# A hybrid decoder layer on eight cores: another order of the input projection's work, and head norms one tile behind instead of two

**Trace summary.** One profiled execution on the slowest core, in us unless ns is written; L12 is line 12 of the kernel. 1 busy time (PEld: TensorE's weight loads), 2 busy tenths in 40 slices (PEclk: granted clock), 3 DMA queues, 4 the chain that ended last, 5 costly groups with the idle time before them and its releaser, 6 DMA issues.

```text
span 601.3 us, 10091 instructions; the slowest of 8 cores (592.6 to 601.3 us)
## 1 busy us (share of the span) xinstructions
PE 464.9 (77%) x3613; PEld 234.2 (39%) x3613; DVE 269.9 (45%) x600; ACT 383.2 (64%) x489; POOL 234.0 (39%) x208
## 2 busy tenths in 40 slices
PE   1559359779699997886676797888789797888875
PEld 0113124243253473332243354444445454445431
DVE  3474376986763002223423436355453544534422
ACT  3276476588284326778777496677768786787830
POOL 4024544565397710000205326053533525355330
PEclk9988688899698998999588698799989998999989
DMA  8884710000834010212910010220212220112223
GB/s 170 213 206 113 140 34 1 1 2 0 140 71 90 0 37 1 41 40 52 178 60 1 2 63 9 71 71 37 71 37 71 72 71 26 60 58 72 71 71 140
DMA packets 11373, 40.04 MB, mean 67 GB/s; under 512 B 1942, under 2 KB 2326, under 8 KB 10398
## 3 DMA queue, kind: packets, MB, share of 16 engines
q1 hardware_dynamic: 8414, 29.05, 15.5%
q0 software_dynamic: 2912, 10.34, 10.6%
HBM read 39.77 MB, written 8.39 MB: 80 GB/s over the span
## 4 chain that ended last, share of the span: by engine, by line
PE 48%; DVE 19%; ACT 16%; issue 9%; POOL 4%; DMA 3%; SPq 0%; DVEq 0%; ACTq 0%; POOLq 0%
PE ps L606 12%; PE ps L704 7%; PE ps L723 7%; PE ps L601 5%; PE ps L757 5%; DVE A L952 5%; PE ps L702 4%; ACT A L850 4%; DVE catT L884 2%; DMA A<-xg 2%; POOL A L1069 2%; DVE small L946 1%; ACT T L816 1%; POOL A L1054 1%; DVE small L947 1%
## 5 line engine op out<-in xcount | busy, mean ns | idle before, releaser
L850 ACT ACTIVATE A<-ps 128x1024 bf16<-128x1024 f32 (+1 forms) x222 | 211.7, 1035 | 76.1 <-PE ps L704 43.3
L606 PE MATMUL ps<-A 128*128 128x512 bf16 x512 | 127.6, 405 | 28.3 <-DVE catT L884 9.8
L723 PEld LDWEIGHTS ps<-vtok,A 128*128 128x128 bf16 x1648 | 79.5, 101 | 90.8 <-issue 54.3
L723 PE MATMUL ps<-vtok,A 128*128 128x65 bf16 x1648 | 87.7, 198 | 30.3 <-DVE A L952 29.0
L606 PEld LDWEIGHTS ps<-A 128*128 128x128 bf16 x512 | 50.5, 102 | 101.1 <-issue 58.5
L704 PE MATMUL ps<-A 128*128 128x512 bf16 x272 | 85.4, 397 | 5.5 <-DVE A L978 3.0
L1054 POOL TENSOR_SCALAR_AFFINE_SELECT A<-A 128x1024 bf16<-128x1024 bf16 x44 | 47.5, 1090 | 97.7 <-ACT A L850 97.6
L757 PE MATMUL ps<-A,catT 128*128 128x512 bf16 x128 | 45.5, 405 | 3.5 <-DVE catT L990 3.5
L702 PE MATMUL ps<-A 68*128 68x512 bf16 x140 | 45.4, 409 | 1.4 <-ACT A L850 0.6
L990 DVE TENSOR_TENSOR catT<-catT,ps 128x512 f32<-128x512 f32 x32 | 21.9, 684 | 49.9 <-PE ps L757 49.7
L757 PE MATMUL ps<-A 128*128 128x512 bf16 x128 | 40.8, 385 | 0.0
(11 more groups left out here) (102 smaller groups left out, 609.6 us busy)
## 6 DMA issues: line engine op xcount, KB each, us to landing
A<-xg SPq DMA_DIRECT2D x16, 512.0 KB, 9.7
catT<-xn SPq DMA_DIRECT2D x16, 512.0 KB, 3.5
y<-catT SPq DMA_DIRECT2D x16, 512.0 KB, 2.7
A<-w_in POOLq DMA_DIRECT2D x5, 1024.0 KB, 9.9
A<-w_out POOLq DMA_DIRECT2D x1, 2048.0 KB, 19.7
A<-A SPq DMA_DIRECT2D x6, 256.0 KB, 2.9
A<-w1k POOLq DMA_DIRECT2D x1, 1024.0 KB, 10.5
A<-w1v POOLq DMA_DIRECT2D x1, 1024.0 KB, 15.7
```

Source lines behind the costliest of these rows:

```text
L606: mm = pe.matmul(bank, wv[:, kc, off:off + 128], xb[kc][:, tgs(tg)], start=(kc == 0), stop=(kc == 7))
L723: mm = pe.matmul(OB[:, g * 512 + j * 65:g * 512 + (j + 1) * 65], P[:, c0:c0 + 128], vtok_v[:, 0 if u["kind"] == "s" else 1, u["kt"], g, :] ...
L850: act.activation(PT[u["idx"] % N_PT][ks, :], SB[u["idx"] % 2][ks, :], AF.Exp, scale=0.125)._wait_ge(*p_s.to(u["idx"] + 1)).then_inc(a_e.se ...
```

**Old kernel.**

| | us |
|---|---|
| median of 3 runs | 600.63 |
| lowest and highest of them | 599.19, 628.34 |
| the profiled execution | 602.38 |
| its span on the slowest core (core 7) | 601.3 |
| spans of the other cores | 592.6 to 597.4 |

**Reference program.**

```python
h = rms_norm(x, norm_g[l])
proj = h @ w_in[l]
(lru_x, lru_z, q, k_c, v_c, k_s, v_s, k_w, v_w, nsa_z, gate_logits) = split_columns(proj)
lru = rg_lru(causal_dwconv(lru_x, conv_w[l], conv_b[l]), lru_wa[l], lru_ba[l], ...)
lru_out = lru * jax.nn.silu(lru_z)
q = rms_norm(q.reshape(B, S, N_HEADS, HEAD_DIM), q_norm_g[l])
nsa = nsa_mixer(q, k_c, v_c, rms_norm(k_s, ...), v_s, rms_norm(k_w, ...), v_w, gate_logits, ...)
nsa_out = nsa * jax.nn.silu(nsa_z)
x = x + jnp.concatenate([lru_out, nsa_out], axis=-1) @ w_out[l]
```

**Patch.** PE: the tz jobs of tg are no longer at the head of tg+1 but behind the gates of tg itself, one behind each GA (those of tg 0 keep their place). The last two tv jobs of a tg move behind the gates, the two before them ahead of the gates. DVE: XB of tg+1 comes ahead of the last two TV of tg. ACT: TZ 12 to 15 come ahead of EA and LN of tg 3, and the sigmoid of the branch gates (`SG`), which stood between projection and attention, comes behind those LN. Norms: NS and NR follow their MM by one tile instead of two, on PE, ACT and DVE. POOL: the five small loads come behind W 0 instead of first; W 5 comes behind the last XC of tg 0, and W 3 behind the last IX of tg 0; both came after the first U in tg 1. Nothing else is added or removed; the arithmetic is the same.

```diff
 def tensor_order():
+    o += [("MM", "tz", i, 0) for i in range(4)]
     for tg in range(1, 4):
-        o += [("MM", "tz", i, 0) for i in range(4 * tg - 4, 4 * tg)]
         o += [("MM", "x", c, tg) for c in range(4)]
...
-        f = f[4:]
+        o += f[4:6]
         for c in range(4):
-            o += [("GA", c, tg)] + f[c:c + 1]
-    o += [("MM", "tv", i, 0) for i in range(12, 16)] + [("MM", "tz", i, 0) for i in range(12, 16)]
+            o += [("GA", c, tg), ("MM", "tz", 4 * tg + c, 0)]
+        o += f[6:8]
+    o += [("MM", "tv", i, 0) for i in range(12, 16)]
...
-    for n in range(26):
+    for n in range(25):
...
-        if n >= 2:
-            o.append(("NS",) + NORMS[n - 2])
+        if n >= 1:
+            o.append(("NS",) + NORMS[n - 1])
 def scalar_order():
...
-    o += [("EA", c, 3) for c in range(4)] + [("LN", c, 3) for c in range(4)]
     o += [("TZ", i) for i in range(12, 16)]
+    o += [("EA", c, 3) for c in range(4)] + [("LN", c, 3) for c in range(4)] + [("SG",)]
...
-            o.append(("NR",) + NORMS[n - 2])
+            o.append(("NR",) + NORMS[n - 1])
 def vector_order():
-    o = [("XB", 0)] + [("CV", c, 0) for c in range(4)]
+    o = [("XB", 0)] + [("CV", c, 0) for c in range(4)] + [("XB", 1)]
...
-        o += [("XB", tg), ("CV", 0, tg), ("CV", 1, tg), ("SC", 0, p)]
-        o += f[0:1] + [("CV", 2, tg), ("SC", 1, p)] + f[1:2] + [("CV", 3, tg)] + f[2:4] + [("SC", 2, p), ("SC", 3, p)] + f[4:]
+        o += [("CV", 0, tg), ("CV", 1, tg), ("SC", 0, p)]
+        o += f[0:1] + [("CV", 2, tg), ("SC", 1, p)] + f[1:2] + [("CV", 3, tg)] + f[2:4] + [("SC", 2, p), ("SC", 3, p)] + f[4:6]
+        o += [("XB", tg + 1)] * (tg < 3) + f[6:]
 def gpsimd_order():
-    o = [("W", 0), ("XC", 0, 0), ("W", 4)] + [("XC", c, 0) for c in range(1, 4)] + [("IX", c, 0) for c in range(4)]
+    o = [("W", 0), ("CP",), ("XC", 0, 0), ("W", 4)] + [("XC", c, 0) for c in range(1, 4)] + [("W", 5)]
+    o += [("IX", c, 0) for c in range(4)] + [("W", 3)]
...
-            if tg == 1 and c == 0:
-                o += [("W", 5), ("W", 3)]
```

More of the change, by code:

```diff
@@ L154, in scalar_order @@
         p = tg - 1
-        o += [("TZ", i) for i in range(4 * tg - 4, 4 * tg)]
+        o += [("TZ", i) for i in range(4 * p, 4 * p + 4)]
         o += [("EA", 0, p), ("EA", 1, p), ("BA", 0, tg), ("EA", 2, p), ("BA", 1, tg), ("EA", 3, p), ("BA", 2, tg), ("LN", 0, p),
@@ L183, in vector_order @@
         f = [("KC",) + j[1:] if j[0] == "kc" else ("TV", j[1]) for j in fillers(tg)]
-        o += [("XB", tg), ("CV", 0, tg), ("CV", 1, tg), ("SC", 0, p)]
-        o += f[0:1] + [("CV", 2, tg), ("SC", 1, p)] + f[1:2] + [("CV", 3, tg)] + f[2:4] + [("SC", 2, p), ("SC", 3, p)] + f[4:]
+        o += [("CV", 0, tg), ("CV", 1, tg), ("SC", 0, p)]
+        o += f[0:1] + [("CV", 2, tg), ("SC", 1, p)] + f[1:2] + [("CV", 3, tg)] + f[2:4] + [("SC", 2, p), ("SC", 3, p)] + f[4:6]
+        o += [("XB", tg + 1)] * (tg < 3) + f[6:]
     o += [("TV", i) for i in range(12, 16)] + [("SC", c, 3) for c in range(4)] + [("C0",)]
-    for n in range(2, 26):
-        o.append(("NR",) + NORMS[n - 2])
+    for n in range(1, 25):
+        o.append(("NR",) + NORMS[n - 1])
         if n == 5:
@@ L838, in scalar_program @@
                     act.activation(KCR, KCR, AF.Exp, scale=-0.5)._wait_ge(*a_kcr.to(1)).then_inc(a_kcr.sem, 1)
+                elif o[0] == "SG":
+                    act.activation(SG[:, :], SG[:, :], AF.Sigmoid)._wait_ge(*v_tv.to(32)).then_inc(a_gt.sem, 1)
                 elif o[0] == "TZ":
@@ L842, in scalar_program @@
                     act.activation(siluz[:, i * 512:(i + 1) * 512], PS[(n - 1) % 4], AF.Silu)._wait_ge(*p_pj.to(n)).then_inc(a_sz.sem, 1)
-            act.activation(SG[:, :], SG[:, :], AF.Sigmoid)._wait_ge(*v_tv.to(32)).then_inc(a_gt.sem, 1)
             for s in aslots:
@@ L993, in gpsimd_program @@
         def gpsimd_program(pool):
-            for dst, src in ((wab, wa_d), (wib, wi_d), (posb[:], pos_d), (w2kb[:], w2k_d), (w2vb[:], w2v_d)):
-                pool.dma_start(out=dst, in_=src).then_inc(d_cp.sem, 16)
             pool.memset(vtok[:, :], 1.0).then_inc(g_ms.sem, 1)
@@ L1012, in gpsimd_program @@
                     pool.dma_start(out=wst[b][:, 0:8 * n], in_=w_in[:, 8 * c0:8 * (c0 + n)]).then_inc(d_w[b].sem, 16)
+                elif o[0] == "CP":
+                    for dst, src in ((wab, wa_d), (wib, wi_d), (posb[:], pos_d), (w2kb[:], w2k_d), (w2vb[:], w2v_d)):
+                        pool.dma_start(out=dst, in_=src).then_inc(d_cp.sem, 16)
                 elif o[0] == "W1":
```

**Estimate beforehand.** No engine was taken as the bound; each stretch was read by the wait ending last. 3.0 + 8.0 + 0.8 + 2.1 - 1.8 + 14.9 = 27.0 us off gave 573.6 against the median of 600.63, range 567.5 to 585.5.

**After the run.** Faster: a run takes 3.3% less time than it did.

The changed kernel takes **579.03 us** (median of 4, 578.67 to 580.93) against 599.91 for the kernel before: ratio **0.967, 95% interval [0.963, 0.971]**. Forecast were 573.6 and a range of 567.5 to 585.5. So the sign and the bulk are as forecast, and the time lies 5.4 us above the forecast, inside its range: of the 27.0 us some 20 came. In two further sets it took 580.13 and 580.45.

What follows compares the result with a forecast made beforehand.

Steps and rivals of the forecast that it cites:

- A: Start of kernel: small loads behind W 0 let x, XB and W 0 come sooner; 3.0 us gained.
- B: First tv job of tg 1: W 5 issued sooner removes most of PE's 9.75 us wait; 8.0 us gained.
- C: Gates of tg 1: tz jobs between the gates instead of in series behind them; 0.8 us gained.
- D: Gates of tg 2: the same tz order shortens ACT's stretch from first sigmoid to EA; 2.1 us gained.
- E: Tg 3: tv jobs ahead of gates and slower gates delay W 1, for which z waits; 1.8 us lost.
- F: Head norms: one tile behind instead of two removes PE's waits, leaving PE the bound; 14.9 us gained at clock 1.00.
- G: Start of attention: SG's new place spares ACT work there; at most 0.2 us, counted as 0.
- Norms at 0.82: Rival, head norms: they run at clock 0.82, costing 9.1 us, so 583; chance 0.2.
- its form in attention: Rival, all PE work from z on: low clock stays on in attention, 42 us more, 616; chance 0.04.
- Early gains smaller: Rival, x loads and gates: x's quarters no sooner, tz holds gates back; 5.9 us less gained, 579.5; chance 0.12.
- W 5 into a crowd: Rival, tg 0: W 5 shares engines with W 4, tz 0 to 3 late; 590 if norms gain only 5.8; chance 0.04.

Runs made afterwards that it cites:

- e1: Changed kernel with the five small loads ahead of W 0 again, though not quite at their old place: 581.48 us.
- e5: Changed kernel with loads W 5 and W 3 back behind the first U of tg 1: 584.03 and 587.27 us.
- e10: Changed kernel with the old order of tz, tv and TZ in tg 3 alone: 577.6 us, 0.962 of the kernel before.
- e4: Changed kernel with head norms two tiles behind again on PE, ACT and DVE: 594.35 to 597.45 us, 0.995 of the kernel before.
- e6: Changed kernel with SG back between projection and attention: 580.74 us, against 580.45 for the changed kernel beside it.
- e8: Changed kernel with W 5 issued behind the four IX of tg 0 instead of ahead: time not resolved, one execution of 580.4 us.
- e9: Changed kernel with W 1 ahead of tg 3's IX, tv 8 and 9 behind tg 3's gates, W 5 behind tg 0's IX: 573.68 us, 0.955 of kernel before.
- e3: Changed kernel with W 1 issued ahead of the four IX of tg 3 instead of behind them: 576.72 us.
- e7: Changed kernel with W 1 ahead of the IX of tg 3 and tv 8 and 9 behind the gates in tg 3: 573.93 and 574.74 us.

**Why the prediction was right, and which steps missed.**

| step | forecast | in the two traces | by an experiment |
|---|---|---|---|
| A | 3.0 | 0.1 (1.7 in the mean) | 1.4 for a part of it (e1) |
| B | 8.0 | B + C 8.4 | 4 to 7 (e5) |
| C, D | 0.8, 2.1 | D 0.6 | C + D about 0.8 |
| E | -1.8 | -3.1 | -2.9 (e10) |
| F | 14.9 | 14.9 | 14.8 (e4) |
| G | 0 | - | 0 (e6) |

The forecast held because its two largest terms, F and in the traces B, did. The misses all point one way: by the norms' first job 6.5 of 12.1 had come.

**A is the step that failed: "I take 3.0, since the engines are what x waits for".** It failed in two places. First, x did not come 3.0 sooner. The prediction's own mark for it is the start of XB of tg 0. On core 4 before it stood at 19.42, and after at 18.14:

```profile
19.42 5.39 DVE L860 SCALAR_TENSOR_TENSOR A<-A,vecs,T 128x512 bf16<-128x512 f32 x8 [11.14 <-ACT T L777]
```

In the mean of the eight cores 19.01 became 17.40, with 0.2 on core 7 and 3.5 on core 1; two more profiles of the changed kernel have 17.38 and 17.99. So taking 2.96 us of q0's transfers out of the way brought x 1.0 to 1.6 sooner, and the engines' time was not all that x waited for.

Second, a part of what came was lost again at tz 0. Core 4 before, on PE's timeline:

```profile
25.09 9.95 PE L606 MATMUL ps<-A 128*128 128x512 bf16 x32 [7.17 <-DMA A<-w_in]
34.88 0.38 PE L615 MATMUL ps<-scr 128*128 128x512 bf16 x1
...
48.54 8.51 PE L601 MATMUL ps<-A 128*128 128x512 bf16 x32
```

The first gate went from 34.88 to 31.98. These 2.9 look like the forecast by luck: x starts 1.4 sooner, and the x jobs happen to take 8.47 instead of 9.95 on this core. tz 0 went from 48.54 to 47.62, only 0.9: the gates ended at 45.86, and PE then waited 1.76 for W 4. The forecast carried x's gain on to tz 0 and, in A, looked at no weight on the way. POOL's timeline and the landings of W 0, W 4 and W 1 on core 4 after:

```profile
12.46 0.73 POOL L1012 DMA_DIRECT2D A<-w_in  x1 [7.58 <-DMA A<-xg]
...
33.03 0.53 POOL L1012 DMA_DIRECT2D A<-w_in  x1 [1.94 <-DMA A<-xg]
...
166.27 0.59 POOL L1012 DMA_DIRECT2D A<-w_in  x1
```

```profile
A<-w_in POOLq DMA_DIRECT2D x1, 1024.0 KB, 10.6
...
A<-w_in POOLq DMA_DIRECT2D x1, 1024.0 KB, 14.3
...
A<-w_in POOLq DMA_DIRECT2D x1, 1024.0 KB, 9.4
```

W 4 waits on POOL for the third quarter of x's second tile (the 1.94), and that tile's load waits for W 0 to have landed. W 0 lands at 12.46 + 10.6 = 23.06, before on this core at 14.93 + 9.9 = 24.8. W 4 then leaves at 33.03 instead of 33.59 and lands at 47.3 instead of 47.0. So 2.5 us at W 0's issue are 1.8 at its landing, 0.6 at W 4's issue and nothing at its landing. Before, W 4 landed 48.54 - 46.99 = 1.55 ahead of tz 0 on this core and 0.2 ahead of it on cores 1 and 6, so no more than that could come through as long as W 4 landed when it did. On core 7 these were 47.75 - (32.00 + 12.8) = 2.95, enough for A, but there W 4 took 14.5 in the changed kernel and landed at 47.2. In the changed kernel W 0 took 10.3 to 10.8 to land on cores 0, 3, 4 and 7, and W 4 left at 32.5 to 33.4; on the others it took 7.9 to 8.8, and W 4 left at 28.6 to 30.7. tz 0 waited on cores 3, 4 and 7 alone. What stretches these loads is open. With the small loads in front (e1) W 0 still took 9.0 to 10.5 and W 4 13.3 to 14.8, against 7.8 to 9.9 and 11.3 to 13.8 in the kernel before, so their place behind W 0 is not it; e5, e8 and e9 rule out W 5; whether it is x's other quarters or the other cores' loads was not tried.

**B and C** came as forecast in the two traces: XB of tg 2 started at 82.88 (82.7 forecast without A) and took 8.35, CV of tg 2 moved 8.5 (8.8). By e5 alone B is 8.1 at CV of tg 3 (139.1 in the mean of the six cores, against 131.1) but 6.4 at the norms' first job. z's shorter wait for W 1 there (1.4 in the mean, against 1.8) is 0.4 of the difference; the rest was not followed up.

**D: mis-sized, 2.1, measured 0.6.** The stretch from first sigmoid to EA is 12.55 (12.5 forecast). But CV of tg 2 moved 8.5 and that sigmoid 126.36 - 118.83 = 7.5: 1.0 was lost ahead of it. ACT is now ready before x: its BA waits 2.63 for the first x job and 0.34 each for the next two, where before it waited for none, and EA and LN of tg 1 are in its order between and behind them. LN so begins 99.17 - 95.99 = 3.2 behind CV instead of 106.81 - 104.53 = 2.3. The product on POOL and the scan on DVE pass it on: the scan at 101.92 waits 0.45 for POOL, and CV 2 behind it begins 9.2 behind CV 0 instead of 8.4, with the squares and the sigmoid behind that. Another 0.4 went between EA and CV. The forecast moved ACT's stretch as a block and did not ask what stood in ACT's order behind a wait.

**E: mis-sized, -1.8, measured -3.1 and -2.9.** Its chain was right: gates every 2.16, W 1 behind the last IX, z waiting for W 1. Two prices were not. The two tv jobs ahead of the gates took 3.36, at the lower clock, and put the first sigmoid 157.24 - 133.99 = 23.25 behind CV of tg 3 instead of 163.75 - 143.11 = 20.64, which is 2.6 and not 1.9; and W 1 took 9.4 for 8.8. Together that is the 1.3. Then, on this core, the 3.02 of waiting was followed by the lower clock as well. Busy time by windows, columns as in the earlier trace rows, core 4, then core 5, which had waited 1.13:

```profile
176.00:180.00 4.00, 4.00 (x12) 1.50 (x13) 4.00 (x2) 3.92 (x6) 4.00 (x3) 0.59 0.00 0
180.00:190.00 10.00, 10.00 (x48) 4.47 (x46) 4.47 (x3) 4.14 (x8) 9.98 (x8) 0.99 0.63 114
214.00:262.00 48.00, 47.77 (x228) 21.28 (x225) 16.45 (x23) 43.26 (x75) 0.01 (x1) 1.00 0.22 50
```

```profile
172.00:180.00 8.00, 7.07 (x32) 3.05 (x33) 5.76 (x5) 7.85 (x12) 8.00 (x7) 1.00 0.00 1
```

At 0.59, mostly the 1.2 GHz level, the z jobs took 29.47 for 27.8. Core 3 is alike (2.43 of waiting, then 0.60 and 29.36), but core 0 waited 2.41 and kept 1.00, so a wait of this length is followed by the lower clock on some cores only. e3 and e7 take these prices off one by one: no wait, 3.4; no tv jobs ahead of the gates, and with them no stall at z 4, 2.4 more (across two sets).

**F** was right: 47.77 of 48 us busy at clock 1.00, third line above, a tile every 1.94, 52.87 in all (52.9 forecast). The forecast put all of the 67.8 before down to waits; on core 7, as in e4, 1.6 of it was one job at the lower clock behind the wait of 2.61 at 231.36, where six cores needed 66. **G** was right.

**The rivals.** "Norms at 0.82" did not happen, as the same line shows, and on all eight cores the clock was 1.00 from 214.6 to 255; nor did its form in attention, which takes what it took before. The peak-current rule of the Trainium skill (TensorE: Matmul & The Clock Gate, Seeing it yourself) is thus not borne out by these 40 us, in which PE was busy for 38.8 to 40.3 on each core. "Early gains smaller", 579.5, gives almost the measured time, but its causes were so only in part: x came 1.0 to 1.6 sooner, between its 0 and the forecast's 3.0, and no gate was held for long by a tz in PE's queue (0.51 once). "W 5 into a crowd" named the right symptom, tz 0 late, with a cause that e8 and e9 take away. The table load's drain (the Trainium skill, ScalarE: Activation LUTs, What ACT_TABLE_LOAD costs) isn't seen here either: in e6 the sigmoid begins 0.02 after its load, at 264.89 + 1.28 = 266.17. z 4 does stall 1.39 in e3, but from the two loads and the sigmoid themselves, which fill ACT there from 175.44 to ZS at 178.57 (core 4).

**What to carry to other kernels.**

When work moves up, list for every stage it reaches the landing time of the weights it needs, on each core: if the load does not move up too, only its cover comes through, 1.55 us here on core 4. And a queue's transfers taken out of the way are not worth their length where other waits remain. A loop over few buffers is read well from the trace (banks, jobs, one wait), and there the forecast held to 0.1 on the slowest core; where several in-order queues meet, a block of one engine's work can't be moved as a block, and each wait inside it has to be asked for again. Before putting filler work ahead of a gate, ask which later load is issued behind that gate: here issuing it ahead and putting the fillers behind was worth another 6 us.

**What was not expected of the hardware.**

- Moving five small loads made W 0's issue 2.3 us sooner in the mean of eight cores (14.47 to 12.17), but tz 0 then came 5.1 us sooner on core 1 and 0.45 later on core 3. In three profiles of the changed kernel tz 0 waited for W 4 on cores 3, 4 and 7, on 2 and 4, and on 0, 2, 3, 4 and 7.
- Untouched attention takes 309.6 to 310.7 or 312.8 to 313.4 us on a core, in both kernels. The kernel before, the stretch from 80 us after its start, core 7 (313.0), then core 4 (309.6):

```profile
368.00:388.00 20.00, 17.00 (x151) 9.11 (x150) 8.39 (x27) 12.78 (x14) 5.74 (x5) 0.74 0.16 53
```

```profile
365.00:385.00 20.00, 15.74 (x165) 9.03 (x168) 8.72 (x29) 14.33 (x16) 5.74 (x5) 0.91 0.14 53
```

The clock of this stretch is 0.74 on the one and 0.91 on the other, and so it is on all cores of the two profiles: 0.74 to 0.76 with the longer form, 0.91 with the shorter. The slowest core of the profile before had the longer form and that after the shorter (310.7), which is the 2.3 us at the end of the table of marks.
